# A token group behind every score tile, convolved features first, sample products in column groups, even turned groups

### What is the reference?

```python
u = h @ W_in + b_in                                   # columns for GLA, mLSTM and DSA
# GLA:   o = (q k^T with decays) v + (q exp(b)) S0      per stream its own S0
# mLSTM: q, k = silu(causal_conv(u_qk)); num = (q k^T w) v + sp * C0 q   per stream its own C0
# DSA:   iscore = sum_h w_h relu(qi_h . ki);  sel = top_k(iscore);  softmax over sel, times v
mix = concat(GLA, mLSTM, DSA) @ W_out
h = LN(ALPHA*h + mix);  h = LN(ALPHA*h + MoE(h))
```

### What was edited?

Every score tile is followed by one token group (nine instead of four). The feature tiles are made in the order of MADE, with the four convolved ones right after the first two, and their silus stand before the copies of tiles 5, 7, 9 and 11 of that order. A sample product takes only the 32 frames of a pair of streams as its stationary columns and writes 32 output rows; the streams go in the order 0, 2, 4, 6, 1, 3, 5, 7. The running maxima of the mLSTM are spread by a transpose instead of a product with the identity. The probability blocks of a head are turned in groups of even size (3 + 3 + 3 instead of 4 + 4 + 1) and copied so.

```diff
...
 FM = 13
+MADE = [F_QI, F_KI, F_BQ, F_BQ + 1, F_BK, F_BK + 1, F_AQ, F_AK, F_CQ, F_CQ + 1, F_CQ + 2, F_CQ + 3, F_CK]
 UNIT = 64
...
         return self.m.at(self.tag + name, shape, at, dtype)
+
+
+def pair_rows(i):
+
+    return slice(2 * SLEN * (i // 2), 2 * SLEN * (i // 2) + 2 * SLEN)
+
+
+EVEN_ODD = [i for odd in range(2) for i in range(odd, NSEQ, 2)]
...
         for t in range(TT):
-            fill = 1 if t in (3, 5, 6, 7) else 0
-            order += [("scores", t, 0)] + [("tokens", *x) for x in others[:fill]]
-            others = others[fill:]
+            order += [("scores", t, 0), ("tokens", *others.pop(0))]
         FILLED = 1 + sum(1 for x in order if x[0] == "tokens")
...
                 sp.dma_start(wc[:, :, :], d["conv_wb"]).then_inc(conv_in, 16)
-                with sp.Fori(1, FM // 2) as r:
-                    for u in range(2):
-                        sp.wait_ge(fm_ready, 6 * r + (3 * u - 3))
-                        sp.dma_start(w[:, u, :, :], d["w_fm"][2 * r + u, :, :, :]).then_inc(w_in[u], 16)
-                sp.wait_ge(fm_ready, 3 * FM - 6)
-                sp.dma_start(w[:, 0, :, :], d["w_fm"][FM - 1, :, :, :]).then_inc(w_in[0], 16)
+                for k in range(2, FM):
+                    sp.wait_ge(fm_ready, 3 * k - 3)
+                    sp.dma_start(w[:, k % 2, :, :], d["w_fm"][MADE[k], :, :, :]).then_inc(w_in[k % 2], 16)
                 sp.wait_ge(bias_added, len(groups))
...
                 for c in range(4):
-                    pool.wait_ge(fm_copied, 3 * (F_BQ + c) + 3)
+                    pool.wait_ge(fm_copied, 3 * MADE.index(F_BQ + c) + 3)
                     if c:
...
                             else:
-                                for j in range(NSEQ):
-                                    nc.tensor.matmul(out[:, 0:P], qiz[i_rows(h), j, :], kiC[i_rows(h), j, :],
-                                                     start=j == 0, stop=j == NSEQ - 1)
+                                for j in EVEN_ODD:
+                                    nc.tensor.matmul(out[pair_rows(j), 0:P], qiz[i_rows(h), j, pair_rows(j)], kiC[i_rows(h), j, :],
+                                                     start=j % 2 == 0, stop=j % 2 == 1)
                                 mm = nc.tensor.matmul(out[:, P:SK], m.fm[i_rows(h), F_QI, q_cols(t)],
...
                     act.wait_ge(fm_ready, 3 * k + c + 1)
-                    nc.scalar.activation(m.fm[:, k, a:b], ps[3 * (k % 2) + c][:, 0:b - a], ACT.Identity,
-                                         bias=bfm[:, k:k + 1]).then_inc(fm_copied, 1)
+                    nc.scalar.activation(m.fm[:, MADE[k], a:b], ps[3 * (k % 2) + c][:, 0:b - a], ACT.Identity,
+                                         bias=bfm[:, MADE[k]:MADE[k] + 1]).then_inc(fm_copied, 1)
                 def token_copy(n):
...
                         k, c = n // 3, n % 3
-                        if c == 0 and k > F_BK and k % 2:
-                            silu((k - F_BK - 1) // 2)
+                        if c == 0 and k in (5, 7, 9, 11):
+                            silu((k - 5) // 2)
                         feature_copy(k, c)
...
                 copy_to(len(copies))
-                silu(3)
                 for t in range(TT + 1):
...
                         for h in range(HA):
-                            for i in range(NSEQ):
-                                T.matmul(gO(h), gqz[g_rows(h), i, :], S0[g_rows(h), i, :], start=i == 0, stop=False, skip_group_check=True)
+                            for i in EVEN_ODD:
+                                T.matmul(bk[pair_rows(i), 1, DVA * h:DVA * h + DVA], gqz[g_rows(h), i, pair_rows(i)], S0[g_rows(h), i, :],
+                                         start=i % 2 == 0, stop=False, skip_group_check=True)
                             mm = T.matmul(gO(h), attm[:, t % 2, h, :], v_a(t, h), start=False, stop=True, skip_group_check=True)
...
                     for p, e in every_two:
-                        mm = T.matmul(pM[:, 2 * e + p, :], over(M[:, slot(t), 2 * p + e:2 * p + e + 1], [P, P]), ident)
+                        mm = T.transpose(pM[:, 2 * e + p, :], over(M[:, slot(t), 2 * p + e:2 * p + e + 1], [P, P]), ident)
                     mm.then_inc(max_ready, 1)
...
                         for p in range(2):
-                            for i in range(NSEQ):
+                            for i in EVEN_ODD:
                                 for e in range(2):
-                                    mm = T.matmul(mI(e, p), mqz[m_rows(e), p, i, :], C0[m_rows(e), p, i, :], start=i == 0, stop=i == NSEQ - 1,
-                                                  skip_group_check=True)
+                                    mm = T.matmul(bk[pair_rows(i), 3 + e, 256 + VE * p:256 + VE * p + VE], mqz[m_rows(e), p, i, pair_rows(i)],
+                                                  C0[m_rows(e), p, i, :], start=i % 2 == 0, stop=i % 2 == 1, skip_group_check=True)
                     mm.then_inc(m_inter, 1)
...
         n_groups = lambda t: -(-len(blocks(t)) // 4)
+
+        def group(t, k):
+
+            size = -(-len(blocks(t)) // n_groups(t))
+            return size * k, blocks(t)[size * k:size * k + size]
         copied_to = [sum(n_groups(t) for t, h in heads[0:2 * p:2]) for p in range(NP + 1)]
...
                     t, h = heads[g]
-                    bl = blocks(t)
                     p = g // 2
...
                         dve.wait_ge(turned, n + 1)
-                        part = bl[4 * k:4 * k + 4]
+                        first, part = group(t, k)
                         rows = max(x[1] for x in part)
-                        nc.vector.tensor_copy(pT[p % 2][0:rows, 4 * k:4 * k + len(part), 1, :],
+                        nc.vector.tensor_copy(pT[p % 2][0:rows, first:first + len(part), 1, :],
                                               pP[n % 2][0:rows, 0:len(part), :]).then_inc(second_copied, 1)
...
                     t, h = heads[g]
-                    bl = blocks(t)
                     p = g // 2
...
                         act.wait_ge(turned, n + 1)
-                        part = bl[4 * k:4 * k + 4]
+                        first, part = group(t, k)
                         rows = max(x[1] for x in part)
-                        nc.scalar.copy(pT[p % 2][0:rows, 4 * k:4 * k + len(part), 0, :],
+                        nc.scalar.copy(pT[p % 2][0:rows, first:first + len(part), 0, :],
                                        pP[n % 2][0:rows, 0:len(part), :]).then_inc(first_copied, 1)
...
                             else:
-                                for c in range(NSEQ):
-                                    nc.tensor.matmul(bank[:, 0:P], qz[rows, j, c, :], kC[rows, c, :],
-                                                     start=c == 0, stop=c == NSEQ - 1)
+                                for c in EVEN_ODD:
+                                    nc.tensor.matmul(bank[pair_rows(c), 0:P], qz[rows, j, c, pair_rows(c)], kC[rows, c, :],
+                                                     start=c % 2 == 0, stop=c % 2 == 1)
                                 mm = nc.tensor.matmul(bank[:, P:SK], q, m.fm[rows, F_CK, PROMPT:ALL])
...
                     t, h = heads[g]
-                    bl = blocks(t)
                     pe.wait_ge(exp_ready, g + 1)
...
                             pe.wait_ge((first_copied, second_copied)[of % 2], copied_to[of // 2] + n - 2 - groups_to[of] + 1)
-                        part = bl[4 * k:4 * k + 4]
+                        first, part = group(t, k)
                         rows = max(x[1] for x in part)
...
```

### What did one profiled run look like?

The page is one execution under the profiler, slowest core; times in us unless marked ns, Lnnn a source line. Parts: engine busy times, 40 slices in busy tenths (PEclk is TensorE's granted clock), DMA queues, the critical chain, the costliest instruction groups (busy, mean ns, idle before and its releaser), DMA issues. The chain is left out here.

```text
span 1272.0 us, 18311 instructions
## 1 busy us (share of the span) xinstructions
PE 1154.5 (91%) x5987; PEld 640.2 (50%) x5988; DVE 667.1 (52%) x1894; ACT 494.5 (39%) x911; POOL 405.4 (32%) x456
## 2 busy tenths in 40 slices
PE   6999999999999799889899899998389999999980
PEld 4645655555555477656686545555333333333320
DVE  5506578999991277267747622226712332233238
ACT  4425357556311222044525511113054444444427
POOL 0010001102898631188208164421113332332220
PEclk9997889999999789599999899998589999999995
DMA  9401000011111100130000154326038789886456
GB/s 354 170 20 33 1 1 1 1 33 34 34 33 36 51 2 5 29 138 2 2 1 2 41 210 164 145 91 258 39 102 255 237 290 297 256 272 222 82 149 214
DMA packets 36769, 136.96 MB, mean 108 GB/s; under 512 B 9626, under 2 KB 13258, under 8 KB 31834
## 3 DMA queue, kind: packets, MB, share of 16 engines
q1 hardware_dynamic: 29210, 108.79, 23.4%
q0 software_dynamic: 7488, 27.27, 9.1%
HBM read 101.24 MB, written 34.80 MB: 107 GB/s over the span
## 5 line engine op out<-in xcount | busy, mean ns | idle before, releaser
L524 PE MATMUL p<-hT,p_wfm 128*128 128x512 f32 (+1 forms) x576 | 188.7, 490 | 0.0
L2387 PE MATMUL p_G<-p_wgu,p_xT 128*64 x416 | 184.8, 597 | 0.5 <-ACT p_xT L2312 0.5
L2389 PE MATMUL p_G<-p_high_gu,p_xT 128*64 128x512 f32 x416 | 184.8, 597 | 0.0
L524 PEld LDWEIGHTS p<-hT,p_wfm 128*128 128x128 f32 x576 | 96.7, 190 | 92.8 <-issue 92.5
L2208 POOL DMA_INDIRECT sum_rows<-p_ys,p_dest_of x26 | 55.7, 2144 | 197.5 <-DVE p_ys L2249 197.5
L2322 ACT COPY p_high_gu<-p_wgu 128x1024 f32 x104 | 101.0, 1042 | 39.4 <-issue 36.7
L2387 PEld LDWEIGHTS p_G<-p_wgu,p_xT 128*64 128x64 f32 x416 | 55.0, 137 | 109.4 <-issue 109.4
L807 DVE TENSOR_SCALAR_CACHE_REDUCE key_bias<-p_score,p_trial 128x272 bf16<-128x272 f32 (+4 forms) x155 | 108.4, 759 | 1.1
L534 PE MATMUL p<-p_wtm,hT 128*128 128x399 f32 x288 | 106.4, 530 | 0.0
L2411 PE MATMUL p_Y<-p_wd,p_heT 128*64 x208 | 93.5, 592 | 3.3 <-DVE p_high_d L2265 3.3
L2413 PE MATMUL p_Y<-p_high_d,p_heT 128*64 128x512 f32 x208 | 93.6, 592 | 0.0
(11 more groups left out here) (475 smaller groups left out, 2144.0 us busy)
## 6 DMA issues: line engine op xcount, KB each, us to landing
p_wgu<-in_w_gu SPq DMA_DIRECT2D x16, 2048.0 KB, 9.4
p_wd<-in_w_down SPq DMA_DIRECT2D x16, 1024.0 KB, 13.1
p_wfm<-in_w_fm SPq DMA_DIRECT2D x13, 512.0 KB, 4.1
p_x<-in_x SPq DMA_DIRECT2D x9, 512.0 KB, 12.1
h_rows<-p_x SPq DMA_DIRECT2D x9, 512.0 KB, 12.4
p_h<-h_rows SPq DMA_DIRECT2D x9, 512.0 KB, 3.3
h_rows<-p_h SPq DMA_DIRECT2D x9, 512.0 KB, 2.6
sum_rows<-p_h SPq DMA_DIRECT2D x9, 512.0 KB, 4.0
```

The lines of the kernel that those rows point to most:

```text
L524: mm = nc.tensor.matmul(ps[3 * u + c][:, 0:b - a], w[:, u, k, :], m.hT[:, k, a:b], start=k == 0, stop=k == KD - 1)
L2387: nc.tensor.matmul(pG[u][low, :], xT[:, u, k, low], wgu[:, ds(slot, 1), k, :].rearrange("p a n -> p (a n)"), start=k == 0, stop=k == KD - 1)
L2389: mm = nc.tensor.matmul(pG[u][high, :], xT[:, u, k, high], high_gu[:, u, k, :], start=k == 0, stop=k == KD - 1)
```

### How long did it take before?

| What | Value |
|---|---|
| Median of 3 runs | 1270.09 us (1269.67 to 1273.88) |
| Profiled execution, its own time | 1273.79 us |
| Its span in the profile | 1272.0 us |
| TensorE busy in the span | 1154.5 us (91%) |
| VectorE / ScalarE / GpSimd busy | 667.1 / 494.5 / 405.4 us |
| Mean granted clock of TensorE | 0.928 |

### What was predicted before the run?

TensorE was taken to set the end of the projection stage, at a granted clock below full. Clock 10, scores 6, GLA 5, attention 7 and the rest 3 sum to 31 us: 1239 us predicted, range 1222 to 1256.

### Did it help?

The edit saved 2.9% of the run time.

The changed kernel takes 1232.82 us in the median (1231.24 to 1236.04, 4 runs) against 1269.88 us (1267.98 to 1273.88, 4 runs): a ratio of 0.9708, 95% interval 0.9687 to 0.9729. That is 37 us less (0.0292 x 1270), between 34 and 40. The profiled execution took 1232.88 us. The one of before took 1273.79 us and is the upper end of its runs, so the two profiles differ by 41 us, some 4 more than the medians.

A forecast was written before the change was run, and what follows sets the result against it.

The forecast's parts named there:

- the products overlap at 50 to 65 ns an instruction: Sample score products: 64 instructions at 150 ns each would overlap at 50 to 65 ns, falling from 9.7 to about 4 us.
- Fuller clock, 10 us: Projection stage: token groups between score tiles keep TensorE's clock near full; at most 17 us come back, 10 counted.
- GLA 5 us, and mLSTM within 3 us for all the rest: Recurrences: GLA products fall by about 6 us, 5 counted; mLSTM products, maxima by transpose and even groups 3 us together.
- Score products 6 us, attention products 7 us: Sample products: scores gain 6 us; sparse-attention products (14.9 us) fall by about 8, 7 counted, TensorE being busy without a break.
- maxima by transpose and even groups bring little: Put at 3 us together with the mLSTM products, since other engines pace most of those stages.
- the later bit search fits into VectorE's slack: Bit search starts some 13 us later; VectorE, busy for only 26.09 of the 85 us from 385 us on, takes it.
- the earlier convolution no longer holds up the end of the stage: Projection stage: the convolution on GpSimd starts earlier and no longer ends the stage; no term of its own in the sum.
- The strongest way to the other side: Features: later search and activations among ScalarE's copies hold banks back, TensorE stands over 30 us, about 1280 us; slower 0.04.

### Why was the prediction right, and which terms were not?

The kernel became 37 us faster (1269.88 to 1232.82 us), and 31 us, 1239 us, had been forecast. The main cause is the products of the sample streams in column groups: with them alone the kernel took 1243.35 us, 28 to 30 us less than the kernel before beside it. They pay because the column groups work at once. With the same narrow stationary parts all written to one column group, the changed kernel took 1258.47 us, and a score product 1.85 us instead of 0.57.

- *That the products overlap at 50 to 65 ns an instruction.* Right, and too careful: 2.6 us for 64 score instructions are 41 ns, and 16 of them follow each other at 36 ns (0.57 / 16). The forecast read this from products in four column groups of 292 columns, 65 ns each; with 128 columns they are shorter still. The Trainium skill, TensorEngine Tiling (Array Packing), section Tiling Modes, says that different tiles load and multiply in parallel; the trace agrees, with 0.57 us in four column groups against 1.85 us in one.
- *Fuller clock, 10 us.* This term was too large. The forecast held that ScalarE and VectorE paced TensorE among the score tiles, and that token groups put there would fill it and keep its clock up. But TensorE waited for no engine there from 102.8 to 163 us, and the new order alone took 1266.23 us, 5 us less than before, with all that it moves. The mean clock of the score tiles did rise from 0.81 to 0.93, with more groups at full clock among them. Yet in the two profiles the other products there, the prompt scores above all, take only some 3 us less (22.8 to 19.5 us), and the 18 token groups together 105.5 us instead of 106.4. Three of those run slowly before and after, 6.6 to 8.3 us instead of 5.6: the first among the score tiles and those behind a run of small products, which the order does not remove.
- *GLA 5 us, and mLSTM within 3 us for all the rest.* These terms were too small: the sample tile of the recurrences fell from 31.6 to 16.4 us. GLA up to the state update took 13.7 us (504.26 to 517.91) and takes 3.4 (488.82 to 492.26); the mLSTM products took 7.0 us and take 1.1. Two things were missed. TensorE set the pace of that whole tile, also in the mLSTM part, where I had put it down to other engines. And it ran there at a granted clock of 0.62, falling to the lower level after some 4 us of these products, so that the same 16 instructions cost 1.99 us and then 3.67. The row that the forecast read, a mean of 346 ns an instruction, hides both. Of the gain 1.8 us came back, as a wait for VectorE.
- *Score products 6 us, attention products 7 us.* Right: 153.10 to 163.19 became 170.44 to 174.37 us, 6.2 less (before, the first two heads took 3.8 us and the last two 6.3, at a lower clock, so some 2.5 us of it is the clock), and the four pairs of the attention's sample tile save 1.9 us each, 7.6 in all.
- *That maxima by transpose and even groups bring little, since other engines pace those stages.* Right: alone they took 1269.07 us, 4 us less (1 to 7). TensorE's busy time for the maxima fell from 11.7 to 6.3 us, but the loop of the recurrences from 71.4 to 70.1 us only; it now waits for VectorE's sums six times, 2.2 us. The even groups give some 3 us, by estimate.
- *That the later bit search fits into VectorE's slack.* Right: VectorE's search and selection ended at 384 us before and end at 397 us after, and TensorE's features run from 236.36 to 409.6 us without a stop.
- *That the earlier convolution no longer holds up the end of the stage.* Right, and worth 2 us: from the first product behind the feature tiles to the recurrences 9.1 us pass in each of the four profiled kernels with the new order, and 11.3 to 11.5 in the three with the old. Before, ScalarE stood 2.8 us for the convolution there, and TensorE then 1.5 us for ScalarE's copy.
- *The strongest way to the other side, features held back for over 30 us by ScalarE.* It did not occur: ScalarE waited 39 us for the convolution in its silus, but TensorE's features took 173.2 us in both kernels.

The three parts measured apart give 30 + 5 + 4 = 39 us by the ratios and 28 + 5 + 3 = 36 us by the medians, and together 37 us; each interval is some 2 to 3 us wide to either side, so the parts add up. That the forecast came out near is in part luck: the clock's term was at least 5 us too large and the recurrences' 7 to 10 us too small, and these errors run against each other.

How the 5 us of the new order divide was not measured by runs of their own. The profiles say that the 2 us behind the features and a wait of 1.3 us for ScalarE behind the score tiles, gone with the new order in every profile, make most of them. That would leave 1 to 2 us to the clock, less than the uncertainty of the run. The score tiles' clock also differs from execution to execution: with the projection unchanged, score tiles and features took 330.1 us in one profile and 326.5 us in another. A stage difference of 3 us between two single profiles is therefore not a finding there.

### What carries over to other kernels?

Where small products use only part of the stationary columns, write them to different groups of 32 output rows: the gain comes from the groups working at once, and of two orders among them neither was better here. Look first for zeroed stationary columns; each of these products multiplied seven eighths of zeros. For a stage of many small products read the timeline for the clock that it ran at, since at the lower level the same products took near twice as long here (3.67 us against 1.99) and shortening them brought that much more; and do not count a mean clock of 0.8 as time that a denser order gives back.

### What was not expected of the hardware?

- Two orders of the products on the column groups came out the same: with neighbours on the same group the 16 instructions took 0.59 us, with neighbours on different ones 0.57.
- A stationary part of 128 columns seems to set a floor of its own: with 64 moving columns an instruction took 120 ns (1.93 us / 16), no less than the 108 ns with 128 moving columns. With 32 stationary columns in one column group it took 63 ns with 64 moving columns and 116 ns with 128, and in four column groups 22 and 36 ns.
- The 64 mLSTM instructions, on two row groups and four column groups, follow each other at 17.5 ns (1.12 us / 64), in a stretch with a granted clock of 0.51. With the products alone changed they took 0.79 us, 12 ns each, with TensorE at its upper level right before and behind them.
